# Hybrid diffusion step with a 32-expert layer: first experts' weights asked for in smaller parts, two rows of expert 1 in spare room, one more empty matmul

## The edit

The weights of the first experts are asked for in smaller parts and at other points of the sync queue's program. Rows 0 to 3 of expert 0's gate/up are asked for one by one as the last four adaLN products end, ahead of the store of the states, and x is loaded ahead of them. Rows 4 and 5 are asked for when the output projection has read the first half of `wout`, rows 6 and 7 at its end. Rows 2 and 3 of expert 1 go to eight pieces of SBUF that the front stage no longer needs (`spare`), half of them before the output projection ends. In exchange expert 2's rows 2 and 3 go to the ring's rows 2 and 3 as soon as expert 0 has used these, and expert 1's products take the rows in the order 2, 3, 0, 1, 4 to 7. For this the first pair of experts has its own code (`first=True`) and the loops over the pairs begin one later. One more empty matmul runs between the first token group's logits and the second group's transposes.

```diff
@@ -80,7 +80,7 @@
     return order
 
 
-FRONT = 28112 + 384
+FRONT = 28112 + 384 + 8
 
 
 class Steps:
@@ -130,7 +130,7 @@
         top_L = top[0]
         r_L = take(5240)
         g2 = take(512)
-        r_mid = take(128 + 768)
+        r_mid = take(128 + 768 + 8)
         top_ra = top[0] + 1032 + 512
         r_E, r_S0, r_ra, r_kb, r_hT = take(1032), take(512), take(2048), take(1024), take(2048)
         r_mod = take(1024)
@@ -170,7 +170,7 @@
                for kind, a in zip(win_cols, (16384, 20480, 0, 4096, 8192))}
         lora1 = view(r_L[:, 0:3072], "p (k r) -> p k r", k=KC)
         w2, a2 = r_L[:, 3072:3584], r_L[:, 3584:4096]
-        mids = view(r_mid[:, 128:], "p (a t) -> p a t", a=3)
+        mids = view(r_mid[:, 128:896], "p (a t) -> p a t", a=3)
         sgw = view(r_ra, "p (n t) -> p n t", n=8)
         V = view(r_V, "p (g n) -> p g n", g=G)
         rT, kT, kkT = (view(a, "p (q t) -> p q t", q=Q) for a in (r_r, r_k, r_kk))
@@ -236,6 +236,9 @@
         rb = r_S0[:, 256:256 + E]
 
         wgu = view(ring[:, 0:16384], "p (k n) -> p k n", k=KC)
+
+        spare = (((r_mod[:, 0:512], r_mod[:, 512:1024]), (r_u[:, 0:512], r_u[:, 512:1024])),
+                 ((r_S, r_mid[:, 392:904]), (r_kk[:, 512:1024], r_S0)))
 
         at_L, at_ra = top_L + 2048, top_ra + 1024
         wdn = [[view(a, "p (m n) -> p m n", m=4) for a in halves] for halves in (
@@ -288,7 +291,7 @@
             kv_mm kk_raw kk_sq kk_mm kk_sqrt kk ex kdb prep_s prep s0_in rsum part_ev m_mm m_ev bt_mm bt_ev il ltn
             yx_ev p_mm p_ev e_mm w_mm w_ev sa_mm sa_ev y_mm o_ev st_mm st_ev ada_acc mod_t mod conv
             cm_mm c_cen c_sq cv_mm c_std c_n2 c_sig c_out vt_mm vt bo gn_mm gn_cen gn_sq gv_mm gn_std
-            gn_out mix_mm mix_ss mix_rs mix_rec gtb mul1 x1 rs_2 a2b b2b h2 h2T_tr h2T logits selm negm
+            gn_out mix_mm mix_ss mix_rs mix_rec wout_half mul1 x1 rs_2 a2b b2b h2 h2T_tr h2T logits selm negm
             expm gate rk_mm rank2 flag cleared sel_ready gathered xt_ready gu_used glu_ready
             lin_ready sig_done act_tmp act_ready act_tr actT_ready dn_used outp_ready gt_tr gt_ready
             lsum bsel_ready selg_ready combined y_added shifted x1_ss sel_half fin v_step a_step po_step gtb_ev mod_out gt2b""".split()
@@ -392,27 +395,48 @@
                 sp.dma_start(ada_slot[:, c % 4, :], ada_w[k * P:(k + 1) * P, 2048 * (b + 1):2048 * (b + 2)])\
                     .then_inc(in_ada[c % 4], 16)
 
+            sp.wait_ge(s["ex"], Q)
+            sp.dma_start(x1, x_in.rearrange("(g p) d -> p g d", p=P)).then_inc(s["in_x1"], 16)
+
+            sp.wait_ge(s["prep"], Q)
+            for k in range(4):
+                sp.wait_ge(s["ada_acc"], 13 + k)
+                load_gu_part(sp, 0, k, 0, 16, 1)
+
             sp.wait_ge(s["st_ev"], 2 * Q)
             for d, out in enumerate((st_f, st_b)):
                 sp.dma_start(out.rearrange("(q h) i j -> (h i) q j", h=2), stS[:, d]).then_inc(s["stored"], 16)
-
-            sp.wait_ge(s["ex"], Q)
-            sp.dma_start(x1, x_in.rearrange("(g p) d -> p g d", p=P)).then_inc(s["in_x1"], 16)
-
-            sp.wait_ge(s["prep"], Q)
-            sp.wait_ge(s["ada_acc"], 16)
-            load_gu(sp, 0, 0)
 
             sp.wait_ge(s["st_mm"], Q)
             sp.wait_ge(s["a2b"], 64)
             for hf in range(2):
                 load_dn(sp, 0, 0, hf)
+
+            def load_spare(k, r, hf):
+
+                sp.dma_start(spare[k - 2][r][hf], gu_src(1, k, k + 1)[:, 0, r * F + hf * 512:r * F + hf * 512 + 512])\
+                    .then_inc(in_gu[3 + k], 16)
+
             sp.wait_ge(s["gn_out"], Q)
             load_dn(sp, 1, 1, 0)
+            sp.wait_ge(s["mod_out"], 64)
+            for hf in range(2):
+                load_spare(2, 0, hf)
+            sp.wait_ge(s["stored"], 32)
+            load_spare(3, 0, 0)
+            load_spare(3, 0, 1)
+            sp.wait_ge(s["wout_half"], 1)
+            load_gu_part(sp, 0, 4, 1, 32)
             sp.wait_ge(s["mix_mm"], 2 * G)
-            load_gu(sp, 0, 1)
+            load_gu_part(sp, 0, 6, 1, 32)
+            sp.wait_ge(s["x1_ss"], 4)
+            for hf in range(2):
+                load_spare(2, 1, hf)
             sp.wait_ge(s["logits"], 2 * G)
             load_dn(sp, 1, 1, 1)
+            load_spare(3, 1, 0)
+            sp.wait_ge(s["selm"], 2)
+            load_spare(3, 1, 1)
 
             def next_gu(before, e):
 
@@ -432,11 +456,32 @@
                     sp.wait_ge(s["dn_used"], before * KC + (4 * hf + 4))
                     load_dn(sp, e, q, hf)
 
-            def load_pairs(base):
-                for k0, rows in ((0, 1), (1, 1), (2, 2), (4, 2), (6, 2)):
-                    sp.wait_ge(s["gu_used"], base * KC + (k0 + rows))
-                    load_gu_part(sp, 1, k0, k0 // 4, 16 * rows, rows)
-                with sp.Fori(0, AHEAD) as i:
+            def load_first():
+
+                for k0 in range(2):
+                    sp.wait_ge(s["gu_used"], k0 + 1)
+                    load_gu_part(sp, 1, k0, 0, 32, 1)
+                sp.wait_ge(s["gu_used"], 4)
+                load_gu_part(sp, 2, 2, 7, 64)
+                for k0 in (4, 6):
+                    sp.wait_ge(s["gu_used"], k0 + 2)
+                    load_gu_part(sp, 1, k0, 1, 32)
+                next_dn(0, 2, 0)
+                sp.wait_ge(s["gu_used"], KC + 4)
+                load_gu_part(sp, 2, 0, 0, 64)
+                sp.wait_ge(s["gu_used"], 2 * KC)
+                load_gu(sp, 2, 1)
+                next_dn(1, 3, 1)
+                next_gu(2, 3)
+
+            def load_pairs(base, first=False):
+                if first:
+                    load_first()
+                else:
+                    for k0, rows in ((0, 1), (1, 1), (2, 2), (4, 2), (6, 2)):
+                        sp.wait_ge(s["gu_used"], base * KC + (k0 + rows))
+                        load_gu_part(sp, 1, k0, k0 // 4, 16 * rows, rows)
+                with sp.Fori(int(first), AHEAD) as i:
                     next_dn(base + i * 2, i * 2 + 2, 0)
                     next_gu(base + i * 2 + 1, i * 2 + 2)
                     next_dn(base + i * 2 + 1, i * 2 + 3, 1)
@@ -459,7 +504,7 @@
                         next_dn(base + (E - 4), E - 2, 0)
                 next_dn(base + (E - 3), E - 1, 1)
 
-            load_pairs(0)
+            load_pairs(0, first=True)
             sp.wait_ge(s["flag"], 1)
             more = sp.value_load(most_i[P - 1:P, 0:1], min_val=0, max_val=N)
             with sp.If(more > S):
@@ -508,7 +553,7 @@
             g, c = divmod(n, 2)
             pe.matmul(ps[4 + n], ident, yacc[:, g, c * 512:(c + 1) * 512], start=True, stop=True)
 
-        def pe_pair(pe, base, i, last_pair=False, turn=0):
+        def pe_pair(pe, base, i, last_pair=False, turn=0, first=False):
 
 
 
@@ -529,17 +574,22 @@
                                   bgu[E * r:E * r + E, hf * 512:hf * 512 + 512], start=True, stop=False)
                 if q == 0:
                     pe.wait_ge(s["xt_ready"], n * 2 + 2)
-                for k in range(KC):
+                for k in (2, 3, 0, 1, 4, 5, 6, 7) if first and q == 1 else range(KC):
+                    in_spare = first and q == 1 and k in (2, 3)
                     if k % 4 == 0:
                         pe.wait_ge(in_gu[k // 4], arrived)
+                    if in_spare:
+                        pe.wait_ge(in_gu[3 + k], 80)
+                    if first and q == 1 and k == 4:
+                        pe.wait_ge(in_gu[7], 80)
                     if last_pair and k in (2, 6):
                         pe.wait_ge(in_gu[2 if k == 2 else 3], turn * 64 + (32 * q + 48))
                     if last_pair and k == 7 and q == 1:
                         pe.wait_ge(in_gu[4], turn * 32 + 48)
                     for r in range(2):
                         for hf in range(2):
-                            last = pe.matmul(ps[r][64 * hf:64 * hf + 64, :], xT[:, k, S * q:S * q + S],
-                                             wgu[:, k, r * F + hf * 512:r * F + hf * 512 + 512],
+                            rows = spare[k - 2][r][hf] if in_spare else wgu[:, k, r * F + hf * 512:r * F + hf * 512 + 512]
+                            last = pe.matmul(ps[r][64 * hf:64 * hf + 64, :], xT[:, k, S * q:S * q + S], rows,
                                              start=False, stop=(k == KC - 1))
                     last.then_inc(s["gu_used"], 1)
                 if q == 0:
@@ -864,6 +914,8 @@
                     last = pe.matmul(ps[2 * g + c], lhs, wout[:, k, c * 512:(c + 1) * 512], start=(k == 0), stop=(k == KC - 1))
                     if k == KC - 1:
                         last.then_inc(s["mix_mm"], 1)
+                if (k, g) == (Q - 1, 1):
+                    last.then_inc(s["wout_half"], 1)
 
             def keep_clock(count):
 
@@ -928,6 +980,7 @@
             logits(0)
             keep_clock(1)
             sum_logits(0)
+            keep_clock(1)
             turn_h2(1)
             pe.wait_ge(s["selm"], 1)
```

(3 more changed lines are left out.)

## The program it belongs to

```python
def trunk_layer(x, mod, s0_f, s0_b, n_seg, p):
    sh1, sc1, gt1, sh2, sc2, gt2 = [mod[:, i][:, None, :] for i in range(N_MOD)]
    h = rms_norm(x, p['pre_mix_g']) * (1.0 + sc1) + sh1
    proj = h @ p['w_in']
    ...
    mix = jnp.concatenate([conv_out, rwkv_out], axis=-1) @ p['w_out']
    x = x + gt1 * rms_norm(mix, p['post_mix_g'])
    h2 = rms_norm(x, p['pre_ffn_g']) * (1.0 + sc2) + sh2
    x = x + gt2 * rms_norm(routed_ffn(h2, p), p['post_ffn_g'])
    return x, s_f, s_b

    # routed_ffn, for the tokens xb of expert e (top 4 of 32 by the router's logits)
        gu = xb @ p['w_gu'][e] + p['b_gu'][e]            # (1024 x 2048) for each expert
        x_glu, x_lin = gu[:, :D_FF], gu[:, D_FF:]
        x_glu = jnp.minimum(x_glu, SWIGLU_LIMIT)
        x_lin = jnp.clip(x_lin, -SWIGLU_LIMIT, SWIGLU_LIMIT)
        act = x_glu * jax.nn.sigmoid(SWIGLU_ALPHA * x_glu) * (x_lin + 1.0)
        out = act @ p['w_down'][e] + p['b_down'][e]      # (1024 x 1024) for each expert
        return out.astype(jnp.float32) * g[:, None]
```

## The kernel as it stood

| what | value |
|---|---|
| median of 3 runs | 1254.7 us (1253.65 to 1258.55) |
| the profiled execution | 1256.05 us, span 1254.0 us |
| mean granted TensorE clock | 0.981 |
| TensorE busy | 1170.7 us (93%) |
| VectorE, ScalarE, GpSimd busy | 411.0, 204.0, 90.5 us |
| bytes moved by DMA | 456.36 MB, mean 364 GB/s over the span |
| the chain that ended last | TensorE 53%, DMA 41% (the gate/up loads 40%) |
| TensorE's wait for gate/up loads | 39.7 us in the expert matmuls of L541 |

### Profiler output for the unedited kernel

The page is one execution under the profiler, slowest core; times in us unless marked ns, Lnnn a source line. Parts: engine busy times, 40 slices in busy tenths (PEclk is TensorE's granted clock), DMA queues, the critical chain, the costliest instruction groups (busy, mean ns, idle before and its releaser), DMA issues.

```text
span 1254.0 us, 15246 instructions
## 1 busy us (share of the span) xinstructions
PE 1170.7 (93%) x6030; PEld 555.5 (44%) x6030; DVE 411.0 (33%) x940; ACT 204.0 (16%) x451; POOL 90.5 (7%) x129
## 2 busy tenths in 40 slices
PE   5999999999999998999999999999999998989897
PEld 3886887774443333333333333333433333333332
DVE  0698768765422121212121311212121221212123
ACT  2311233342211101010101111111101011111102
POOL 1002553422000000000000000000000000000000
PEclk9999999999899999999999999999999999999999
DMA  9901353309999999999999999999999999999995
GB/s 369 387 11 58 153 231 135 135 16 384 418 429 433 432 429 429 429 430 430 431 434 433 426 432 433 432 422 425 417 431 433 434 433 426 430 434 433 421 426 235
DMA packets 36393, 456.36 MB, mean 364 GB/s; under 512 B 4832, under 2 KB 5360, under 8 KB 15368
## 3 DMA queue, kind: packets, MB, share of 16 engines
q1 hardware_dynamic: 34480, 451.82, 85.5%
q0 software_dynamic: 1568, 3.98, 1.0%
q10 hardware_dynamic: 312, 0.11, 0.0%
HBM read 454.56 MB, written 1.34 MB: 364 GB/s over the span
## 4 chain that ended last, share of the span: by engine, by line
PE 53%; DMA 41%; DVE 4%; issue 1%; ACT 1%; SPq 0%; ACTq 0%; DVEq 0%
DMA ring<-in_w_gu 40%; PE bank L541 24%; PE bank L578 5%; PE bank L660 4%; PE bank L762 2%; PE bank L864 2%; PE bank L772 1%; PE bank L503 1%; PE bank L493 1%; PE bank L670 1%; PE bank L771 1%; PE bank L655 1%; PE bank L711 1%; PE bank L601 1%; DMA front<-in_const 1%
## 5 line engine op out<-in xcount | busy, mean ns | idle before, releaser
L541 PE MATMUL bank<-ring,front 128*64 128x512 f32 x2048 | 470.2, 615 | 39.7 <-DMA ring<-in_w_gu 39.7
L541 PEld LDWEIGHTS bank<-ring,front 128*64 128x64 f32 x2048 | 146.3, 141 | 361.4 <-issue 288.3
L1350 DVE TENSOR_SCALAR front<-bank 128x512 f32<-128x512 f32 x32 | 22.1, 691 | 519.5 <-PE bank L541 519.5
L578 PE MATMUL bank<-front 128*64 128x512 f32 x512 | 113.4, 595 | 8.1 <-ACT front L989 8.1
L578 PE MATMUL bank<-ring,front 128*64 128x512 f32 x512 | 113.4, 595 | 5.2 <-ACT front L989 5.2
L981 ACT ACTIVATE front<-front 128x512 f32<-128x512 f32 x32 | 20.1, 629 | 526.0 <-DVE front L1350 526.0
L1373 DVE COPY front<-bank 64x512 f32<-64x512 f32 x32 | 21.9, 683 | 165.4 <-PE bank L578 165.4
L578 PEld LDWEIGHTS bank<-front 128*64 128x64 f32 x512 | 35.3, 137 | 75.9 <-issue 64.0
L578 PEld LDWEIGHTS bank<-ring,front 128*64 128x64 f32 x512 | 36.4, 137 | 71.9 <-issue 71.4
L503 PE MATMUL bank<-front 128*128 128x512 f32 x136 | 62.9, 605 | 0.9 <-DVE front L1373 0.9
L1467 DVE SCALAR_TENSOR_TENSOR front<-front 128x286 f32<-128x286 f32 x120 | 59.4, 540 | 0.5
(11 more groups left out here) (258 smaller groups left out, 1005.6 us busy)
## 6 DMA issues: line engine op xcount, KB each, us to landing
ring<-in_w_gu SPq DMA_DIRECT2D x54, 4096.0 KB
ring<-in_w_down SPq DMA_DIRECT2D x32, 2048.0 KB, 19.9
front<-in_w_down SPq DMA_DIRECT2D x32, 2048.0 KB, 19.7
ring<-in_w_gu SPq DMA_DIRECT2D x18, 2048.0 KB
ring<-in_ada_w SPq DMA_DIRECT2D x24, 1024.0 KB, 11.1
ring<-in_w_in SPq DMA_DIRECT2D x5, 2048.0 KB, 20.0
ring<-in_w_out SPq DMA_DIRECT2D x1, 4096.0 KB, 13.3
ring<-in_w_gu SPq DMA_DIRECT2D x4, 1024.0 KB
```

The lines of the kernel that those rows point to most:

```text
L541: last = pe.matmul(ps[r][64 * hf:64 * hf + 64, :], xT[:, k, S * q:S * q + S], wgu[:, k, r * F + hf * 512:r * F + hf * 512 + 512], start=Fa ...
L578: last = pe.matmul(ps[2][64 * c:64 * c + 64, :], actT[:, m, 64 * hf:64 * hf + 64], wdn[q][hf][:, m, c * 512:(c + 1) * 512], start=(k == 0) ...
```

## Forecast, written ahead of the run

The weight stream was taken to bound the expert stage; 6.9 us from a dry queue, perhaps 1 to 2 from the clock, less 1 to 3 for later preloads, made about 7 us: 1247.5 us, range 1243 to 1252.5.

## On the chip

New time over old: 0.996, so close to no change.

| | before | after |
|---|---|---|
| median | 1254.11 us (1252.32 to 1258.55, 11 runs) | 1249.46 us (1248.03 to 1252.68, 11 runs) |
| ratio | | 0.996, 95% interval [0.995, 0.997] |
| profiled execution, span | 1256.05 us, 1254.0 us | 1248.67 us, 1246.5 us |

The change is worth 4.65 us by the medians (3.8 to 6.3 us by the interval).

A forecast was written before the change was run, and what follows sets the result against it.

The forecast's parts named there:

- The stage is bound by the weight stream at 431 GB/s: Expert stage: DMA engines busy throughout from 420 to 620 us; one expert's 12.6 MB take 29.2 us, TensorE needs about 26.4.
- The stream starts about 9 us earlier and x leaves the busy time: First gate/up load: asked for from adaLN products at 271.47 us, not 281.20; moving 1.05 MB of x saves 2.4 us.
- Spare rows as 4.9 us of stream: Expert 1's gate/up: 2.1 MB held in spare room, counted as 4.9 us of stream.
- The queue is dry when the last part of expert 2's gate/up is asked for, so the gain is 6.9 us: Queue empty at 368.85 us, when TensorE frees expert 1's second half; stream stands at 370.9 instead of 377.8 us.
- the sum: 6.9 us from the dry queue, perhaps 1 to 2 from the clock, less 1 to 3 for later preloads: about 7.
- The empty matmul holds the clock at even odds, worth 1 to 2 us of room: Router, 318 to 326 us: 24 gather matmuls fall from 4.32 to about 2.7 us, freeing later room 1 to 2 us sooner.
- The feared delay of the router by the early loads: Early loads share DMA engines with modulation-row copies, so experts start 8 us later: about 1262 us; slower given 0.07.
- The chances: Whole kernel: faster by over 0.5% 0.57, within 0.5% 0.36, slower 0.07.
- the 16 us of stream counted at first: Weight stream: some 9 us earlier start, 2.4 us for x and 4.9 us for spare room, which room limits.

## Afterwards

### Why the prediction's time held and its sum did not

The main cause: the stream of weights, which sets the pace of most of the 32 experts, is 5.6 us further at expert 4, where TensorE now first waits for it, and the time falls by 4.65 us (1254.11 to 1249.46 us, ratio 0.996 [0.995, 0.997]). Two parts make it together. Asking for expert 0's first gate/up rows and x earlier puts the stream ahead; holding two rows of expert 1 in spare room, so that rows of expert 2 can follow sooner, lets it stay there. With the early loads alone the kernel took 1251.45 us and the stream was 2.5 us ahead; with everything but the early loads it took 1255.3 us, ratio 1.0003 [0.9989, 1.0017]; with the early loads and the projection's weight room refilled by halves, but without the spare rows (and without the empty matmul, which was worth nothing), 1251.34 us and 2.9 us ahead.

Step by step, the prediction of 1247.5 us (1243 to 1252.5):

- **The stage is bound by the weight stream at 431 GB/s.** Right: 430 GB/s after as well, and what made the stream earlier made the kernel faster.
- **The stream starts about 9 us earlier and x leaves the busy time.** Right: the first loads are asked for 8.6 us earlier, counted from the output projection (16.6 us ahead of it instead of 8.0).
- **Spare rows as 4.9 us of stream.** Mis-sized in kind: they move no byte earlier by themselves, they are room. Without the early loads they gave nothing (1255.3 us); on top of them they are worth about 2.6 us of stream and 1.8 us of time by the medians, with overlapping intervals.
- **The queue is dry when the last part of expert 2's gate/up is asked for, so the gain is 6.9 us.** This step failed. That load was asked for at 366.81 us and stood behind others: the DMA engines were fully busy from 360 to 376 us, and counting seven loads of 4.19 MB (9.73 us each at 431 GB/s) back from the landing at 441.44 us, its stream began at 373.3 us, where the prediction had 370.9. Before, the same count from 445.94 us gives the 377.8 us that the prediction had for it. That is 4.5 us by the clock of the two profiles and 5.6 us counted from the output projection, which began 1.14 us later in this execution: not a queue run dry, but how far ahead the stream already was, set the gain.
- **What the sum left out.** The next request, expert 0's down weights, waits for copies of the modulation rows. Before, 4.2 MB of gate/up filled that wait. Now these have arrived early, and from 284 to 292 us the engines move 170 GB/s instead of 419: 8 us x 249 GB/s are 2.0 MB or 4.6 us of stream. By the engines' busy share, 0.63, only 3.0 us of the 8 were idle. So of 8.6 + 2.4 us (x) some 6.4 to 8.0 remain by these accounts, and 5.6 are measured. Part of the pause the early loads make themselves: GpSimd's wait for four 8 KB writes ahead of the copies grew from 2.22 to 5.95 us. With the request no longer held the engines moved 413 GB/s there, the stream was 2.0 us further than with the whole change, and the kernel took 1245.71 us, ratio 0.9934 [0.9911, 0.9958].
- **The empty matmul holds the clock at even odds, worth 1 to 2 us of room.** It held it: 1.00 instead of 0.55 to 0.60, the 2.4 GHz level throughout, and the first expert started 36.2 us after the projection instead of 38.4. It was worth nothing: without it the kernel took 1247.63 us, 1.8 us less by the medians with overlapping intervals, and the stream was the same within 0.2 us. That fits loads that were still queued behind one another when TensorE freed rows earlier.
- **The feared delay of the router by the early loads** did not come: the copies began 3.7 us later, but the first expert started 2.2 us sooner after the projection's start than before.
- **The chances.** Over half was put on a gain above 0.5%; it is 0.4%. The forecast gain, 7 us, is 1.5 times the measured one.
- **The near time is in part luck.** The sum took its 6.9 us from a limit that was not reached. What set the gain instead was the pause, which the sum did not have, and that the spare rows are only room: of the 16 us of stream counted at first these left 5.6. That this lies close to the limit is chance.

What stays open: asking for the down weights without the wait moved the stream by 2.0 us of the 3.0 us that were idle, and the early start, x and the pause add up to 6.4 to 8.0 us where 5.6 are measured; the runs do not tell where these differences of 1 to 2 us lie.

On the grown wait for the small writes: the Trainium skill, page "DMA: Bandwidth & Descriptors", section "Queues, rings and completion order", says that an engine serves the queues that have work in turn, one packet at a time. The traces agree as far as they go. In the changed kernel itself it can't be told, as the DMA rate was down to 13 GB/s (287 to 288 us) when the wait for the 8 KB writes ended. But with the down loads no longer held, the writes of GpSimd's queue had landed by 285.47 us, after a wait of 6.05 us, when the engines had moved 4.9 MB since the first weight load (356 GB/s from 271.80 us on) and 8.4 MB of weights had been asked for on the sync queue.

### What to carry to other kernels

Bytes moved earlier help a stream only if every later request can follow without a pause: after an early load, look in the windows for the first stretch where the DMA rate falls, and at which wait the queue stands there. Early requests and extra room are two halves of one change; here the room gave nothing when tried alone, and the early requests gave about half. A faster stage ahead of a bound stream is worth what it lets the stream do, here nothing, however clearly the trace shows it faster.

### What the runs showed of the hardware

The clock after the last wait decides about 1.55 us of a single run. After each wait of TensorE for weights 32 matmuls follow; in most experts a slow one costs nothing, since the stream sets the pace (with the change 32 matmuls took 7.11, 8.81 and 7.11 us after the landings at 441.44, 470.68 and 499.89 us, and these lie 29.2 us apart all the same), but the last wait has no stream behind it. Before, they ran at a mean granted clock of 0.81, partly at the 1.2 GHz level, after a stretch of 8.5 us with TensorE busy for 5.93; after, at 1.00, after 8.6 us with 7.72 busy. Windows before, then after:

```profile
1160.00:1168.50 8.50, 5.93 (x28) 1.73 (x24) 0.00 (x0) 0.00 (x0) 0.00 (x0) 0.99 0.95 407
1168.50:1177.20 8.70, 8.66 (x33) 2.64 (x34) 0.00 (x0) 0.00 (x0) 0.00 (x0) 0.81 1.00 424
```

```profile
1154.00:1162.60 8.60, 7.72 (x40) 2.21 (x32) 0.41 (x1) 0.33 (x1) 0.00 (x0) 1.00 0.99 423
1162.60:1169.70 7.10, 7.06 (x33) 2.25 (x33) 0.00 (x0) 0.00 (x0) 0.00 (x0) 1.00 0.99 420
```

In the chain of waits these are 8.64 us before and 7.09 us after. It is not the change: the second profile of the changed kernel has 8.62 us there, and the kernel without spare rows 7.09. The other 1.4 us by which the two profiles differ more than the medians lie between the landings at 825.83 and 934.65 us of before (108.8 us; after 107.4). The DMA engines are busy throughout there, but move 425 GB/s before (820 to 930 us) and 430 after (815.5 to 925.5 us). One expert later the landing lies 138.1 us after the first in this profile and 136.6 to 136.8 us in all seven others, so I take it for a slower stretch of that one execution; there is no second profile of the kernel before that would show it.
